# One encoder layer on eight cores: a weight split moved by one slot, the stick-breaking products all on VectorE, one transposed item a slot later, and the last down product in whole fp32

## The edit

It has four parts:

1. **No split beside the second query.** At slot `("Q", "s", 1)`, `split_to(0)` issues no split. The split of key block `("K", "s", 3)`, which stood there, comes with the next slot, `("K", "s", 2)`.
2. **Late seventh transposes.** In the hand-written list, `wt6 low7` becomes `low7`, `wt6`: the transposes of item 6 come one slot later, and the lower scan of item 7 stands ahead of them.
3. **Full last down product.** The slot `("down", 21)` is no longer in `SPLIT`. TensorE multiplies `FP` by the raw slot in whole fp32, one product of 512 columns for each of the two banks. ScalarE and VectorE no longer split this slot, nor the last tile's `FP`.
4. **Both halves' products on VectorE.** `times(x, c)` issues the product right behind the scan of its half. The ten lower products leave GpSimd. One semaphore, `b_w`, counts both halves.

```diff
-SPLIT = [n for n, s in enumerate(SLOTS) if s[0] in ("K", "V", "b", "down")]
+SPLIT = [n for n, s in enumerate(SLOTS) if s[0] in ("K", "V", "b") or s[0] == "down" and s[1] < NF - 1]
...
-            his, los = split_to(min(done_or_begun + PAIRS - 1 - held, in_reach, SPLIT.index(LAST_VALUE) + 1))
+            wait_for_query = SLOTS[n] == ("Q", "s", 1)
+            his, los = split_to(0 if wait_for_query
+                                else min(done_or_begun + PAIRS - 1 - held, in_reach, SPLIT.index(LAST_VALUE) + 1))
...
-            "wav2 y2 wt4 up5 low5", "", "wav3 y3 z4 sig6", "wt5 up6 sig7", "low6", "up7", "wt6 low7", "", "",
+            "wav2 y2 wt4 up5 low5", "", "wav3 y3 z4 sig6", "wt5 up6 sig7", "low6", "up7", "low7", "wt6", "",
...
-            ahead = ("down", f - DOWN_LAG + 1 + spare) if f + 1 >= DOWN_LAG else ("b", f + B_GROUP + 1)
+            ahead = ("down", min(f - DOWN_LAG + 1 + spare, NF - 2)) if f + 1 >= DOWN_LAG else ("b", f + B_GROUP + 1)
...
-                        act.wait_ge(b_wu, x - 1)
-                        act.wait_ge(b_w, x - 1)
+                        act.wait_ge(b_w, 2 * (x - 1))
...
                 def product(f):
+                    if f == NF - 1:
+                        return
                     act.wait_ge(f_p, f + 1)
...
+                def times(x, c):
+
+                    rows = sb_item(x)[0]
+                    dve.wait_ge(s_z, 1)
+                    dve.wait_ge(b_sc, 2 * x + 2 - c)
+                    dve.wait_ge(b_be, 2 * x + 2 - c)
+                    w = BETA[0:rows, x % 2, 512 * c:512 * c + 512]
+                    dve.tensor_tensor(w, w, KEEP[0:rows, x % 2, 512 * c + 1:512 * c + 513], ALU.mult).then_inc(b_w, 1)
...
-                def low(x):
-                    rows = sb_item(x)[0]
-                    pool.wait_ge(b_sc, 2 * x + 2)
-                    pool.wait_ge(b_be, 2 * x + 2)
-                    w = BETA[0:rows, x % 2, 0:512]
-                    pool.tensor_tensor(w, w, KEEP[0:rows, x % 2, 1:513], ALU.mult).then_inc(b_w, 1)
...
-                            pe.wait_ge((b_w, b_wu)[j // 4], x + 1)
+                            pe.wait_ge(b_w, 2 * x + 2 - j // 4)
...
                 def down(n, f):
+                    wait_weights(pe, n)
+                    if f == NF - 1:
+
+                        pe.wait_ge(f_p, NF)
+                        for c in range(2):
+                            pe.matmul(bank(4 + c), FP[:, f % 2, :], raw(n)[:, c * 512:(c + 1) * 512],
+                                      start=False, stop=True).then_inc(f_o, 1)
+                        return
```

More of the change, by code:

```diff
@@ L309, in build @@
         b_z, b_m, b_kp, b_be = sem("b_z"), sem("b_masked"), sem("b_keep"), sem("b_beta")
-        b_sc, b_tr = sem("b_products"), sem("b_transposed")
-        b_wu, b_w = sem("b_upper_weights"), sem("b_lower_weights")
+        b_sc, b_w, b_tr = sem("b_products"), sem("b_weights"), sem("b_transposed")
         b_wh, b_wl, b_hh, b_hl, b_hc = (sem("b_weights_hi"), sem("b_weights_lo"), sem("b_halo_hi"), sem("b_halo_lo"),
@@ L1120, in up @@
                                            ALU.mult, ALU.mult).then_inc(b_sc, 1)
[L1122 to L1126, removed]
+                    times(x, 1)
                 def low(x):
@@ L1133, in low @@
                                            KEEP[0:rows, x % 2, 512:513], ALU.mult, ALU.mult).then_inc(b_sc, 1)
+                    times(x, 0)
+                def times(x, c):
[5 more added lines that the diff above has]
+                    dve.tensor_tensor(w, w, KEEP[0:rows, x % 2, 512 * c + 1:512 * c + 513], ALU.mult).then_inc(b_w, 1)
                 def wt(x):
@@ L1309, in wt @@
                                      WH[:, :, :, r, c:c + HALO].bitcast(f32)).then_inc(b_hc, 1)
-                run = {"subln": subln, "low": low, "wt": wt, "final": final}
+                run = {"subln": subln, "wt": wt, "final": final}
                 for step in steps:
@@ L1671, in down @@
                 def down(n, f):
-                    w = pair(n)
[L1673 to L1677, removed]
+                    wait_weights(pe, n)
+                    if f == NF - 1:
+                        pe.wait_ge(f_p, NF)
+                        for c in range(2):
+                            pe.matmul(bank(4 + c), FP[:, f % 2, :], raw(n)[:, c * 512:(c + 1) * 512],
+                                      start=False, stop=True).then_inc(f_o, 1)
+                        return
+                    w = pair(n)
+                    for c, a, b in ((0, 0, 0), (0, 0, 1), (1, 0, 0), (1, 0, 1), (0, 1, 0), (1, 1, 0)):
                         if f == 0 and a == b:
@@ L1683, in down @@
                         last = pe.matmul(bank(4 + c), GH[:, f % 4, a, :], w[:, b, c * 512:(c + 1) * 512],
[L1684 to L1688, removed]
+                                         start=f == 0 and a == b, stop=False)
+                    last.then_inc(f_dn, 1)
                 run = {"mm": mm, "row_sums": row_sums, "score": score, "turn": turn_, "av": av, "norm": norm,
```

## What the kernel has to compute

```python
h = rms_norm(x, norm_mix_g)
proj = h @ w_in          # dq, dk, dv, sq, sk, sv and two gates
y_diff = differential_attention(dq, dk, dv, rel_bias, lam, ...)
# stick-breaking: A[t,s] = beta[t,s] * prod_{s<j<t}(1 - beta[t,j]), s < t
y_sb = stick_breaking_attention(sq, sk, sv)
x = x + (sigmoid(g0) * (y_diff @ w_branch_diff) + sigmoid(g1) * (y_sb @ w_branch_sb)) @ w_out
h = rms_norm(x, norm_ffn_g)
up = h @ w_ffn_up
a = causal_depthwise_conv(up[..., :D_FF], conv_w, conv_b)     # width 3
x = x + (gelu(a) * up[..., D_FF:]) @ w_ffn_down
return rms_norm(x, norm_final_g)
```

## Where the time went without the edit

| what | before |
|---|---|
| median of 2 runs | 440.07 us (439.9 to 440.24) |
| profiled execution, its own time | 439.48 us |
| its span on the slowest core, core 7 | 437.7 us |
| spans of the eight cores | 433.2 to 437.7 us |
| TensorE busy | 424.0 us, 97% |
| VectorE busy | 262.7 us, 60% |
| ScalarE busy | 193.3 us, 44% |
| GpSimd busy | 27.8 us, 6% |
| HBM read | 70.44 MB |

### Profiler output for the unedited kernel

One profiled execution on the slowest core, in us unless ns is written; L12 is line 12 of the kernel. 1 busy time (PEld: TensorE's weight loads), 2 busy tenths in 40 slices (PEclk: granted clock), 3 DMA queues, 4 the chain that ended last, 5 costly groups with the idle time before them and its releaser, 6 DMA issues. The chain is left out here.

```text
span 437.7 us, 7363 instructions; the slowest of 8 cores (433.2 to 437.7 us)
## 1 busy us (share of the span) xinstructions
PE 424.0 (97%) x2910; PEld 379.6 (87%) x2910; DVE 262.7 (60%) x495; ACT 193.3 (44%) x344; POOL 27.8 (6%) x42
## 2 busy tenths in 40 slices
PE   7999999999999999989999999999999999999993
PEld 6789997799977899957898989999999988888992
DVE  2794724675115744147866656583474887777784
ACT  3973321423222332245342442311285776676564
POOL 1005000100000000002202102030000000000001
PEclk9999999999999999989999999999999999999999
DMA  7982030222101100220240049999999999999501
GB/s 196 354 281 99 1 117 29 97 92 101 49 0 49 48 2 1 64 81 16 82 144 1 1 124 310 322 342 364 303 298 373 297 327 321 349 323 330 191 0 48
DMA packets 21474, 71.44 MB, mean 163 GB/s; under 512 B 2424, under 2 KB 3740, under 8 KB 21440
## 3 DMA queue, kind: packets, MB, share of 16 engines
q1 hardware_dynamic: 21152, 70.45, 48.3%
q10 hardware_dynamic: 288, 0.52, 0.5%
HBM read 70.44 MB, written 0.52 MB: 162 GB/s over the span
## 5 line engine op out<-in xcount | busy, mean ns | idle before, releaser
L1391 PE MATMUL PS<-HT,WA 128*128 128x512 f32 x288 | 69.3, 394 | 0.0
L1391 PEld LDWEIGHTS PS<-HT,WA 128*128 128x128 f32 x288 | 53.4, 189 | 12.4 <-issue 1.3
L1377 PE MATMUL PS<-WA,HT 128*128 128x256 f32 x384 | 48.3, 284 | 0.0
L1410 PE MATMUL PS<-WA,HT 128*128 128x256 f32 x384 | 48.0, 285 | 0.0
L1377 PEld LDWEIGHTS PS<-WA,HT 128*128 128x128 f32 x384 | 46.7, 191 | 1.3 <-issue 1.1
L1410 PEld LDWEIGHTS PS<-WA,HT 128*128 128x128 f32 x384 | 46.6, 192 | 0.9 <-issue 0.8
L1626 PEld LDWEIGHTS PS<-H,RBW 128*128 128x128 f32 x288 | 34.9, 190 | 1.4
L1626 PE MATMUL PS<-H,RBW 128*128 128x130 f32 x288 | 35.2, 275 | 0.0
L940 DVE TENSOR_TENSOR WA<-RA,WA 128x1024 fp32r<-128x1024 f32 x23 | 28.0, 1219 | 8.7 <-ACT WA L704 8.6
L1436 PE MATMUL PS<-HQ,RA 128*128 128x130 f32 x256 | 30.7, 276 | 0.3 <-DVE VS L1002 0.3
L1436 PEld LDWEIGHTS PS<-HQ,RA 128*128 128x128 f32 x256 | 29.7, 190 | 0.7 <-issue 0.4
(11 more groups left out here) (170 smaller groups left out, 699.9 us busy)
## 6 DMA issues: line engine op xcount, KB each, us to landing
RBW<-in_weights SPq DMA_DIRECT2D x72, 512.0 KB, 8.2
RA<-in_weights SPq DMA_DIRECT2D x48, 512.0 KB, 6.3
XT<-in_xt SPq DMA_DIRECT2D x7, 512.0 KB, 10.2
RA<-in_weights SPq DMA_DIRECT2D x4, 256.0 KB, 8.8
XO<-in_xt SPq DMA_DIRECT2D x1, 520.0 KB, 13.2
BT<-in_rel_win SPq DMA_DIRECT2D x1, 512.0 KB
GF<-in_norm_final_g SPq DMA_DIRECT2D x1, 512.0 KB, 8.5
packed<-in_packed SPq DMA_DIRECT2D x1, 316.0 KB, 13.0
```

The source lines that it names most:

```text
L1377: last = pe.matmul(PS[:, groups[g][4], part % 2 * 256:(part % 2 + 1) * 256], HT[:, j, 4 * kh + k, part * P:(part + 1) * P], w[:, i, k, :], ...
L1391: last = pe.matmul(bank(groups[g][4]), w[:, i, k, :], HT[:, j, k, c * 512:(c + 1) * 512], start=k == 0 and i == j, stop=k == KT - 1 and i ...
L1410: last = pe.matmul(PS[:, groups[g][4], x * 256:(x + 1) * 256], HT[:, j, 4 * kh + k, kt * P:(kt + 1) * P], w[:, i, k, :], start=kh == 0 and ...
```

## Expected

TensorE, busy 97% of the span, was taken as the bound, with its own work and few waits. Terms −3.65 + 1.6 + 0.77 − 0.6 − 0.5 = −2.4 us took 440.07 to 437.7 us; range 434.9 to 440.1.

## On the chip

Run time stayed within half a per cent, down by 0.36%.

| what | before | after |
|---|---|---|
| median of the runs | 439.76 us (41 runs) | 437.98 us (42 runs) |
| ratio after to before, 95% interval | | 0.9964 (0.995 to 0.9978) |
| profiled execution, its own time | 439.48 us | 438.08 us |
| its span on the slowest core | 437.7 us, core 7 | 436.1 us, core 6 |

The forecast was 437.7 us. The gain is real and small, 1.6 us by the ratio, and far inside the 2% that were called no change.

The account below looks back on a forecast made before the run.

Parts of the forecast that it names:

- First scores' stop and clock: At L1546's first scores, moving the split removes the 2.08 us wait and 1.57 of low clock: 3.65 us gained on core 7.
- E: Rival, chance 0.11: the scores find another late input or the clock falls for another reason; 1.57 us less gain, 439.3.
- Wait at L1575: At the first weighted values, VectorE's longer queue makes a new TensorE wait of 1.6 us, bounds 0 to 2.3.
- B: Rival, chance 0.20: VectorE's idle gaps take all lower products, so no new waits come; 435.3 us.
- Second scores: At the second four heads' scores (L1546), two lower products add 0.77 us net, a stop of about 1.0; bounds 0 and 1.42.
- The other five products: Remaining lower products on VectorE: cost nothing, hidden behind its waits for TensorE; up to 0.71 us each without that cover.
- Seventh transposes: The 0.84 us wait for GpSimd's product goes, 0.25 comes at the gate's PSUM bank: gain 0.6, bounds 0.1 and 0.84.
- Last down product: At the kernel's end, the 0.60 us wait goes and the last tile's chain shortens: gain 0.5 us, bounds 0.2 and 0.9.
- D: Rival, chance 0.05: products on VectorE cost 1.34 us each, not 0.69, lengthening both new waits; 442.5 us.
- C: Rival, chance 0.12: the new wait at L1575 is 2.1 us and the clock falls there, costing 1.57 more; 439.8 us.
- core 7 stays the slowest: Forecast for the slowest core: core 7 at 435.3 us stays above core 5, which reaches 433.9.

## Looking back

### Why the prediction was right, and where it missed

The time is 0.3 us from the forecast, and the mechanism is the forecast one: one stop taken away, two smaller ones put in, by VectorE's queue. That the number came so close is in part luck. The forecast took 2.4 us off 440.07, the median of two runs; the median of 41 is 439.76, and the measured gain is 1.6, two thirds of the forecast one. Term by term:

- **First scores' stop and clock, forecast −3.65 on core 7.** From the start of the twelve matmuls ahead of them to the first mask, core 7 took 193.52 − 183.00 = 10.52 us; core 6 now takes 188.56 − 181.86 = 6.70. So −3.8. E, the rival without this gain, falls. The rows of core 7 before, and the first of core 6 after:

```profile
183.00 3.02 PE L1391 MATMUL PS<-HT,WA 128*128 128x512 f32 x12
...
185.85 1.04 PE L1516 MATMUL PS<-SU,ones 128*128 128x260 f32 x4
...
193.52 0.42 DVE L1109 TENSOR_TENSOR PS<-PS,packed 36x256 f32<-36x256 f32 x1 [4.60 <-PE PS L1546]
...
181.86 3.02 PE L1393 MATMUL PS<-HT,WA 128*128 128x512 f32 x12
```

- **Wait at L1575, forecast 1.6.** It is 1.72. B (none) falls with it. The working was near throughout: VectorE's stretch from the first mask to the first `WX` half grew by 2.22 us, forecast 2.0. What it left out is that a stop also loses the overlap of two groups; the stretch W grew by 2.02.
- **Second scores, forecast +0.77 and a stop of 1.0.** The stop is 1.23, the stretch Z +1.10. The upper product of item 4 does take 0.69 again and gives back the 0.65. But a lower product adds more than the 0.71 that I had read from an upper scan and its product: behind a lower scan, as at 205.90, the next operation starts 207.87 − 205.90 = 1.97 us later, against 1.20 without a product, so 0.77. Two of them make 1.54, less 0.65 is 0.9, and the wait grew by 1.23 − 0.26 = 0.97. The rest of the 1.10 is that the weighted values behind the first stop take 1.26 us where they took 1.12: the lost overlap again.
- **The other five products, forecast nothing.** They cost 0.33 to 0.36, in T; the forecast has 0.25 of that in its next term, as the gate's bank. Without the late transposes TensorE waits 1.19 at the gate.
- **Seventh transposes, forecast 0.84 less 0.25, −0.6.** −1.06 and +0.36 make −0.70, with 0.15 of wait at the gate's bank.
- **Last down product, forecast −0.5.** −0.50 in every kernel that has it.
- **D, products of 1.34 us, falls:** they take 0.69.

**The step that failed** is C's: that a stop of 2.0 leaves the clock up and one of 2.08 takes it down, so that the new wait costs no clock below 2.1. The clock fell on core 6 behind 1.72. Therefore also "core 7 stays the slowest" was wrong, and the reason for the slowest core's time is another: by my sum core 7 should have come to 435.3, and it came to 434.4; core 6 came to 436.1 by its clock. The two nearly cancel, and the forecast profited. Nor is core 7's fall of 3.3 us all the change's: its five stretches shrank by 2.1 us together, and 1.1 more is that TensorE came to the sums of `SU` at 184.76 in place of 185.85, after a wait for the first weights of 0.64 in place of 1.60, which no part of the change touches. The reading error was to draw a limit from one stop of each kind, 2.0 and 2.08, on different cores.

The Trainium skill, GPSIMD Engine Reference, section Engine selection, would put the products on VectorE, and the durations bear its rule out: 0.69 us against 1.1 to 2.1. The kernel with them on GpSimd is nonetheless 3.5 us faster on the typical core (430.65 against 434.2), because in the changed kernel TensorE waits for VectorE's queue, and with the late transposes it never waits for GpSimd's product.

### What to carry to other kernels

A faster engine for an operation helps only if its queue has room: count what stands behind the operation until the next place where the critical engine waits. Here the ten products of 0.7 us cost 3.3 us, nearly all of it by the first five. When parts of a change have different signs, compare them by stretches of the critical engine's timeline, which repeat to 0.07 us, and not by the total of the slowest core, which hid a 0.5 us part altogether; three of the four parts together have a ratio of 0.9864 to the kernel before, where all four have 0.9964. And a stop on TensorE costs more than its length on some of the cores, so with eight cores and the slowest as the metric, removing one long stop is worth more than the typical core shows.

### What the hardware showed that I had not expected

The odds of a lower clock behind a stop. I took every stop of TensorE of 1 us or more behind the first 60 us of the span, over the profiled executions of before, after and the six experiments that have one, eight cores each:

| stop, us | stops | clock below 1.00 in the windows behind |
|---|---|---|
| 1.0 to 1.64 | 74 | 0 |
| 1.70 to 1.98 | 15 | 3 (1.72, 1.88, 1.93) |
| 2.08 to 2.98 | 15 | 9 |
| 3.17 | 8 | 7 |

A stop of 2.81 and one of 3.17 kept the full clock, and one of 1.72 lost it, so a single length doesn't decide; what else does, the runs don't show. All falls but one cost 1.5 to 1.7 us; the one that lasted 6 us, on core 6 behind 3.17, cost 2.8.
